# Attention's filling work cut into one small piece per pair of score matmuls, in one PSUM bank, with PV over three banks

**Trace summary.** The page is one execution under the profiler, slowest core; times in us unless marked ns, Lnnn a source line. Parts: engine busy times, 40 slices in busy tenths (PEclk is TensorE's granted clock), DMA queues, the critical chain, the costliest instruction groups (busy, mean ns, idle before and its releaser), DMA issues.

```text
span 1539.1 us, 25354 instructions; the slowest of 8 cores (1532.3 to 1539.1 us)
## 1 busy us (share of the span) xinstructions
PE 1460.5 (95%) x10115; PEld 884.7 (57%) x10115; DVE 707.4 (46%) x979; ACT 455.5 (30%) x795; POOL 69.7 (5%) x97
## 2 busy tenths in 40 slices
PE   5789899899879998999999999999999999999996
PEld 2344444567658665666654466664456665446655
DVE  2166377634455548444442244443234444223477
ACT  3256351377763222222210022220012222002244
POOL 1112110000000000000000000000000000000000
PEclk9899999999989999999999999999999999999999
DMA  9886314301407622253234442524444424255205
GB/s 217 155 192 170 79 32 91 56 1 38 102 1 189 114 56 55 56 101 65 55 69 82 93 86 55 97 42 82 75 90 77 89 42 83 53 100 108 56 13 207
DMA packets 44117, 131.74 MB, mean 86 GB/s; under 512 B 3809, under 2 KB 15074, under 8 KB 43874
## 3 DMA queue, kind: packets, MB, share of 16 engines
q0 software_dynamic: 23856, 90.44, 32.1%
q1 hardware_dynamic: 19858, 38.63, 7.8%
q10 hardware_dynamic: 288, 1.05, 0.4%
HBM read 212.16 MB, written 8.39 MB: 143 GB/s over the span
## 4 chain that ended last, share of the span: by engine, by line
PE 88%; DMA 4%; DVE 4%; issue 2%; ACT 1%; SPq 0%; DVEq 0%; ACTq 0%; POOL 0%; POOLq 0%
PE psum L213 87%; DMA arena<-xT_own 2%; DVE arena L235 2%; ACT arena L229 1%; DVE arena L241 1%; DMA arena<-xT_oth 1%; PE psum L217 1%; DMA arena<-rope 1%; DVE arena L907 0%; DVE arena L239 0%; DVE arena L257 0%; SPq L260 0%; DVE arena L252 0%; DVEq L1418 0%; DVEq L173 0%
## 5 line engine op out<-in xcount | busy, mean ns | idle before, releaser
L213 PE MATMUL psum<-arena 128*128 128x344 bf16 (+8 forms) x9881 | 1451.7, 307 | 67.2 <-ACT arena L229 19.9
L213 PEld LDWEIGHTS psum<-arena 128*128 128x128 bf16 x9881 | 869.3, 98 | 631.5 <-issue 97.0
L241 DVE SCALAR_TENSOR_TENSOR arena<-psum,arena 128x1026 f32<-128x1026 f32 (+1 forms) x208 | 248.8, 1203 | 352.1 <-ACT arena L229 331.8
L229 ACT ACTIVATE arena<-psum,arena 128x1026 f32<-128x1026 f32 (+6 forms) x127 | 130.0, 1026 | 761.0 <-PE psum L213 760.3
L235 DVE TENSOR_TENSOR arena<-psum,arena 128x512 f32<-128x512 f32 (+8 forms) x250 | 163.4, 658 | 284.9 <-PE psum L213 222.2
L229 ACT ACTIVATE arena<-arena 128x4 f32<-128x4 f32 (+11 forms) x284 | 156.8, 566 | 203.9 <-DVE arena L235 137.5
L229 ACT ACTIVATE arena<-psum 128x1024 bf16<-128x1024 f32 (+5 forms) x271 | 170.6, 665 | 108.7 <-PE psum L213 71.0
L235 DVE TENSOR_TENSOR arena<-arena 128x256 f32<-128x256 f32 (+10 forms) x265 | 168.7, 666 | 41.4 <-ACT arena L229 17.3
L245 DVE TENSOR_SCALAR arena<-arena 128x1024 bf16<-128x1024 f32 (+5 forms) x49 | 33.5, 705 | 69.1 <-DMA arena<-xT_own 38.6
L241 DVE SCALAR_TENSOR_TENSOR arena<-arena 128x342 bf16<-128x342 f32 (+4 forms) x100 | 55.5, 602 | 4.7 <-ACT arena L229 3.0
L260 POOL DMA_DIRECT2D arena<-wup x22 | 16.4, 743 | 561.3 <-PE psum L213 540.6
(11 more groups left out here) (22 smaller groups left out, 16.5 us busy)
## 6 DMA issues: line engine op xcount, KB each, us to landing
arena<-wup POOLq DMA_DIRECT2D x22, 2048.0 KB, 14.3
arena<-wdn POOLq DMA_DIRECT2D x12, 1536.0 KB, 10.6
arena<-xT_nat SPq DMA_DIRECT2D x16, 513.0 KB, 12.6
arena<-win POOLq DMA_DIRECT2D x4, 2048.0 KB, 26.3
arena<-xT_oth SPq DMA_DIRECT2D x16, 512.0 KB, 5.4
arena<-wout POOLq DMA_DIRECT2D x4, 2048.0 KB, 21.2
arena<-xT_own SPq DMA_DIRECT2D x14, 513.0 KB, 11.4
y<-arena SPq DMA_DIRECT2D x12, 384.0 KB, 3.0
```

The lines of the kernel that those rows point to most:

```text
L213: return S_.op("pe", lambda e: e.matmul(out, lhsT, rhs, start=start, stop=stop, skip_group_check=skip), reads, writes)
L229: return S_.op("act", lambda e: e.activation(out, in_, func, **kw), reads, writes)
L241: return dve(lambda e: e.scalar_tensor_tensor(out, in0, scalar, in1, op0, op1), reads, writes)
```

**Old kernel.**

| what | value |
|---|---|
| time, median of three runs | 1540.74 us (1540.3 to 1612.31) |
| time of the profiled execution | 1540.67 us |
| its span, slowest core | 1539.1 us (all cores 1532.3 to 1539.1) |
| TensorE busy | 1460.5 us, 95% |
| VectorE busy | 707.4 us, 46% |
| ScalarE busy | 455.5 us, 30% |
| chain that ended last | TensorE 88%, DMA 4%, VectorE 4% |
| mean granted TensorE clock | 0.985 |
| attention, 310 to 460 us: 64 matmuls of 128 columns | 4.2 us busy |
| 56 transposes of 128 columns | 5.6 us busy |
| 28 copies of 257 columns out of PSUM (VectorE) | 12.5 us busy, 0.448 us each |
| 4 copies of 1,024 columns out of PSUM, 4 squares of the same (VectorE) | 4.9 us and 4.9 us busy |

**Reference program.**

```python
def attend_block(qblk):                      # 8 query heads, 2 kv heads, head size 128
    s = jnp.einsum('bqkgd,bskd->bkgqs', qblk, k).astype(jnp.float32) * scale
    p = jax.nn.softmax(s, axis=-1).astype(v.dtype)
    return jnp.einsum('bkgqs,bskd->bqkgd', p, v)
...
def fourier_group(f, w_fmix):                # 8 groups of 128 channels
    fg = f.reshape(B, S, FOURIER_GROUPS, FOURIER_GROUP_DIM).astype(jnp.float32)
    spec = jnp.fft.fft2(fg, axes=(1, 3), norm='ortho').real.astype(f.dtype)
    return jnp.einsum('bsgc,gcd->bsgd', spec, w_fmix).reshape(B, S, FOURIER_WIDTH)
...
a_out = rmsnorm(attention_group(q, k, v), attn_out_g[l])
f_out = rmsnorm(fourier_group(f, w_fmix[l]), fourier_out_g[l])
mix = jnp.concatenate([a_out, f_out], axis=-1)
h = h + jnp.einsum('bse,ed->bsd', mix, w_out[l])
u2 = rmsnorm(h, norm2_g[l])
up = depthwise_conv_centred(jnp.einsum('bsd,df->bsf', u2, w_up[l]), conv_w[l], conv_b[l])
gate, val = up[..., :D_FF], up[..., D_FF:]
h = h + jnp.einsum('bsf,fd->bsd', jax.nn.silu(gate) * val, w_down[l])
return rmsnorm(h, final_g)
```

**Change tried.** The filling work becomes a queue of pieces, and every step of the loop takes one of them (two in the first two steps). A Fourier unit is two pieces of two matmuls, a set of eight transposes two pieces, the halo's steps two to eight pieces. All pieces share PSUM bank 7, and a new unit takes it over when the last one has been copied out. PV takes banks 4, 5 and 6 in rotation, two for each head; each is divided by its sums and copied out on its own, and the squares for the norm are put two steps later. The four early Fourier output tiles are built in halves of 512 channels (four pieces, two copies), and start at step 73 in place of 100, with the halo's pieces between them; the loads that were issued at step 99 are issued at step 70. Behind the loop only calls are adapted. `halo_pv`, `halo_f` and `atail` are cut up in the same manner as the functions shown.

```diff
         scale = 1.0 / float(np.sqrt(HD))
         zb = [0]
+        zbanks = [7]
 
         def z_bank():
-            b = 6 + zb[0] % 2
+            b = zbanks[zb[0] % len(zbanks)]
             zb[0] += 1
             return b
...
         def z_unit(g, par, a):
-            def go():
-                b = z_bank()
+            st = {}
+
+            def part(ts):
+                if 0 in ts:
+                    st["b"] = z_bank()
+                b = st["b"]
                 rank = par == 0 and a == 0
-                for t in range(4):
+                for t in ts:
                     ap, key = fold_at(par, a, t, g)
                     mm(ps(b, NF), ap, csf[:, 2 * par + a, t, :], t == 0, t == 3 and not rank,
                        [key, ("CSF", 0)], [("ps", b)])
+                if 3 not in ts:
+                    return
                 if rank:
                     mm(ps(b, NF), f_lo[0:1, 4, g * 128:(g + 1) * 128], rkt[0:1, :], False, True,
                        [("f_lo", 4, g // 4), ("rkt", 0)], [("ps", b)])
                 copy_any(1, ZT[:, a, g, par:2 * NF:2], ps(b, NF), [("ps", b)], [("ZT", a, g, par)])
-            return go
+            return [lambda: part((0, 1)), lambda: part((2, 3))]
+
+        def tr_parts(src, skey, evict):
+            st = {}
+
+            def part(hs_):
+                if 0 in hs_:
+                    st["b"] = z_bank()
+                pb = ps_bf(st["b"], 1)
+                for h in hs_:
+                    tr(pb[:, h * 128:(h + 1) * 128], src[:, h * 128:(h + 1) * 128], ident,
+                       [skey] + KI, [("ps", st["b"])])
+                if 7 in hs_:
+                    evict(pb.rearrange("p (h t) -> p h t", t=128), ("ps", st["b"]))
+            return [lambda: part((0, 1, 2, 3)), lambda: part((4, 5, 6, 7))]
 
...
         def halo_s():
-            b = z_bank()
-            for kv in range(2):
-                for sc in range(16):
+            st = {}
+
+            def part(i):
+                if i == 0:
+                    st["b"] = z_bank()
+                b = st["b"]
+                for kv, sc in [(u // 16, u % 16) for u in range(8 * i, 8 * i + 8)]:
                     c = (kv * 16 + sc) * 8
                     mm(ps(b)[:, c:c + 8].rearrange("p (h t) -> p h t", t=2), kT[:, kv, sc * 128:(sc + 1) * 128],
                        qT[:, 4 * kv:4 * kv + 4, 1024:1026], True, True,
                        [("kT", sc), ("qT", kv, 8)], [("ps", b)])
-            act(PTh, ps(b, 256), AF.Exp, [("ps", b)], [("PTh", 0)], scale=scale)
+                if i == 3:
+                    act(PTh, ps(b, 256), AF.Exp, [("ps", b)], [("PTh", 0)], scale=scale)
+            return [lambda i=i: part(i) for i in range(4)]
 
...
         for g in range(8):
             for a in range(2):
                 for par in range(2):
-                    fill.append(z_unit(g, par, a))
-        fill.extend([halo_s, halo_pv, halo_tr, halo_f, halo_ss])
+                    fill.extend(z_unit(g, par, a))
+        nop = lambda: None
+        halo = [halo_s(), halo_pv(), [halo_tr] + halo_f(), [halo_ss, nop, nop, nop]]
+        later = collections.defaultdict(list)
+        B3 = (4, 5, 6)
 
         pairs = [(q0, h, sp) for q0 in (0, 512) for h in range(NH) for sp in range(8)]
 
 
         def pv_pair(p):
             q0, h, sp = pairs[p]
-            for j in range(2):
+            n = p // 8
+            bk = (B3[2 * n % 3], B3[(2 * n + 1) % 3])
+            order = [(j, tl) for j in range(2) for tl in range(4)]
+            if sp == 0:
+                order = [(j, tl) for u in range(2) for j in range(2) for tl in (2 * u, 2 * u + 1)]
+            for j, tl in order:
                 sc = 2 * sp + j
-                for tl in range(4):
-                    c = (tl % 2) * 129
-                    mm(ps(4 + tl // 2)[:, c:c + 129], PT[p % NP][:, j * 512 + tl * 128:j * 512 + (tl + 1) * 128],
-                       Vaug[:, sc, h // 4, 0:129], sc == 0 and tl % 2 == 0, sc == 15,
-                       [("PT", p % NP), ("V", sc), ("V", 99)], [("ps", 4 + tl // 2)], skip=True)
+                c = (tl % 2) * 129
+                mm(ps(bk[tl // 2])[:, c:c + 129], PT[p % NP][:, j * 512 + tl * 128:j * 512 + (tl + 1) * 128],
+                   Vaug[:, sc, h // 4, 0:129], sc == 0 and tl % 2 == 0, sc == 15,
+                   [("PT", p % NP), ("V", sc), ("V", 99)], [("ps", bk[tl // 2])], skip=True)
             if sp < 7:
                 return
             rl, rlk = stat_slot(4)
             rlkeys = stat_keys(rlk)
-            pv = psum_t[:, 4 * 512:6 * 512].rearrange("p (b c) -> p b c", c=512)[:, :, 0:258].rearrange(
-                "p b (t c) -> p b t c", c=129)
-            pk = [("ps", 4), ("ps", 5)]
-            rl4 = rl.rearrange("p (b t) -> p b t", t=2).unsqueeze(3)
-            recip(rl4, pv[:, :, :, 128:129], pk, rlkeys)
-            tt(O_sb[:, :, h, :].rearrange("p (b t) c -> p b t c", t=2), pv[:, :, :, 0:128],
-               rl4.to_broadcast([128, 2, 2, 128]), ALU.mult, pk + rlkeys, [("O_sb", h)])
-            stt(sqa.rearrange("p (t c) -> p t c", t=4), O_sb[:, :, h, :], 1.0 / 1024.0, O_sb[:, :, h, :], ALU.mult,
-                ALU.mult, [("O_sb", h)], [("sqa", 0)])
-            red(ssh[:, :, h], sqa.rearrange("p (t c) -> p t c", t=4), [("sqa", 0)], [("ssh", h)])
+            for b in range(2):
+                pv = ps(bk[b], 258).rearrange("p (t c) -> p t c", c=129)
+                recip(rl[:, 2 * b:2 * b + 2].unsqueeze(2), pv[:, :, 128:129], [("ps", bk[b])], rlkeys[2 * b:2 * b + 2])
+                tt(O_sb[:, 2 * b:2 * b + 2, h, :], pv[:, :, 0:128],
+                   rl[:, 2 * b:2 * b + 2].unsqueeze(2).to_broadcast([128, 2, 128]), ALU.mult,
+                   [("ps", bk[b])] + rlkeys[2 * b:2 * b + 2], [("O_sb", b, h)])
+
+            def squares():
+                stt(sqa.rearrange("p (t c) -> p t c", t=4), O_sb[:, :, h, :], 1.0 / 1024.0, O_sb[:, :, h, :], ALU.mult,
+                    ALU.mult, [("O_sb", 0, h), ("O_sb", 1, h)], [("sqa", 0)])
+                red(ssh[:, :, h], sqa.rearrange("p (t c) -> p t c", t=4), [("sqa", 0)], [("ssh", h)])
+            if n < 15:
+                later[p + LAG + 2].append(squares)
+            else:
+                squares()
 
...
 
         outp = {}
         OT = [4, 5, 6, 0, 1, 2, 3, 7]
-        ET = [100, 108, 116, 124]
-        NEARLY = len(ET)
-        outb = {t: 6 if i < NEARLY else (0, 4)[(i - NEARLY) % 2] for i, t in enumerate(OT)}
+        NEARLY = 4
+        outb = {t: (0, 4)[(i - NEARLY) % 2] for i, t in enumerate(OT)}
         fnb = {t: 0 if i < NEARLY else (i - NEARLY + 1) % 3 for i, t in enumerate(OT)}
+
+        def out_early(t, it):
+            i0, st = (128 * (t - 4), 1) if t >= 4 else (1 + 128 * (3 - t), 2)
+            sb = {}
+
+            def part(j):
+                if j % 2 == 0:
+                    sb["b"] = z_bank()
+                b = sb["b"]
+                for g in (2 * j, 2 * j + 1):
+                    for a in range(2):
+                        mm(ps(b)[:, (g % 4) * 128:(g % 4 + 1) * 128], ZT[:, a, g, i0:i0 + 128],
+                           AB[:, g, a * st, :], a == 0, a == 1,
+                           [("ZT", a, g, 0), ("ZT", a, g, 1), ("AB", g), ("ABm", g // 2)], [("ps", b)])
+                if j % 2 == 1:
+                    c0 = 256 * (j - 1)
+                    dve(lambda e: e.tensor_copy(fcp[:, c0:c0 + 512], ps(b)), [("ps", b)], [("fcp", j // 2)])
+                if j < 3:
+                    return
+                ms, sk = stat_slot(1)
+                mskeys = stat_keys(sk)
+                fk = [("fcp", 0), ("fcp", 1)]
+                stt(sqj, fcp, 1.0 / 1024.0, fcp, ALU.mult, ALU.mult, fk, [("sqj", 0)] + mskeys, accum=ms)
+                r, rkeys = rstd_from_ms(ms, mskeys, 128, 1)
+                later[it[0] + 2].append(lambda: tsc(f_n[0], fcp, r[:, 0:1], None, ALU.mult, None, fk + rkeys,
+                                                    [("f_n", 0)]))
+            return [lambda j=j: part(j) for j in range(4)]
 
...
-                ms, sk = stat_slot(1)
-                mskeys = stat_keys(sk)
-                dve(lambda e, src=pout: e.tensor_copy(fcp, src), pk, [("fcp", 0)])
-                pout, pk = fcp, [("fcp", 0)]
-                stt(sqj, fcp, 1.0 / 1024.0, fcp, ALU.mult, ALU.mult, pk, [("sqj", 0)] + mskeys, accum=ms)
-            else:
-                ms, mskeys = mean_square(pout, pk, 128, 1024)
+            ms, mskeys = mean_square(pout, pk, 128, 1024)
             r, rkeys = rstd_from_ms(ms, mskeys, 128, 1)
-            if outb[t] == 6:
-                tsc(f_n[0], pout, r[:, 0:1], None, ALU.mult, None, pk + rkeys, [("f_n", 0)])
-                return
             act(f_n[fnb[t]], pout, AF.Identity, pk + rkeys, [("f_n", fnb[t])], scale=r[:, 0:1])
 
...
             for dc in dcs:
                 dma("sp", hT[:, dc, :], x_d[:, dc * NOWN:(dc + 1) * NOWN], [], hkeys(dc, 0, NOWN), f"hx{dc}")
 
+        it = [0]
         for p in range(128 + LAG):
+            it[0] = p
```

(124 more changed lines are left out.)

**Effect.** Change in run time: -0.25%.

The kernel takes 1537.89 us (median) with the change and 1541.26 us without it, measured side by side. The ratio is 0.9975, 95% interval 0.9967 to 0.9984: 3.8 us faster (2.5 to 5.1), where 12 us were forecast. The medians are over all executions; the ratio leaves out the slow ones, in which cores of a die showed a lower granted clock.

What follows compares the result with a forecast made beforehand. Attention was taken as bound by TensorE, with ScalarE also near its limit. Savings of 4.5 us (first half) and 7.5 us (second half) sum to 12 us: 1529 us predicted, range 1520 to 1538 us.

Steps and rivals of the forecast that it cites:

- the price of the single filling bank: In attention: one filling bank is free again about a pair later; only transposed evictions cost, 0.4 us each, 3.2 us.
- First half, steady rounds: Attention's first half: three PV banks remove most of TensorE's 0.5 us wait for VectorE per head, 9 x 0.5, about 4.5 us.
- The start: First Fourier units of attention: no loss forecast; a 257-column copy takes 0.45 us, so the bank is soon free.
- Second half: Attention's last four rounds, 13.4 us each against 9.6 us needed, lose about 15 us; spread filling should gain 7.5 us.
- ScalarE's logarithms: Second half of attention: each still waits for half a copy and a whole square, perhaps 1.0 us for each of four tiles.
- eight transposed evictions in one bank: Second half of attention: evictions of 1.22 us outlast the pair that hides them, 0.4 us each, 3.2 us.
- the clock and other uneven stretches: Second half of attention: some 4 us gained on top of about 3.5 us from the late rounds.
- The strongest way to the other side: Filling in attention: some 45 reuses of the single bank stall TensorE 0.4 us each, 18 us, about 1546 us; no chance given.
- Behind attention: After attention: nothing changes; that part is TensorE's and shifts along with its start.

**Why the prediction was right in direction and wrong in size.**

The forecast was 12 us: 4.5 us in the first half, from a third bank for PV, and 7.5 us in the second half, from filling work spread in small pieces. Measured were 3.8 us, 2.5 to 5.1. The step that failed is the price of the single filling bank: the prediction put it at nothing in the first half and at 3.2 us in the second, and it gave no price to the two pieces in each of the first two steps.

The main cause: the bank that PV won was taken from the filling work, and the single filling bank gave back most of the gain. PV on three banks is worth 7.0 us of attention (178.4 us with two, 171.4 us with three, all else equal). Against that stand two losses. At the start 4.7 us were lost: with a second bank for the first four units attention took 168.4 us (3.1 us less than with the change), and with one piece per step there in place of two it took 166.8 us (another 1.6 us). In the second half the single filling bank cost 3.5 us net: with two filling banks, and PV back on two, from step 74, attention took 167.9 us; with PV on two banks in both kernels the second filling bank is worth 5.3 us there (79.9 to 74.6 us). So attention's median over the eight cores fell by only 0.9 us (172.3 to 171.4 us). The kernel's time is that of its slowest core, where attention fell by 3.4 us (174.8 to 171.4 us); before the change the four cores with the lowest granted clock in the second half (0.937 to 0.945, the others 0.957) took up to 2.5 us longer there than the others, and with the change all had 1.00. That the clock made this difference is not shown by a run of its own.

- **First half, steady rounds: right.** The forecast was 0.5 us per head from three PV banks, 4.5 us in all. Eight pairs (one head) went from 9.85 to 9.31 us, 0.54 us less. That the stretch from the 16th to the 72nd exponential was shorter by just 4.5 us (69.0 to 64.5 us) is in part luck: six steady rounds gave 3.2 us, and 1.3 us came in the last eight pairs (9.9 to 8.6 us), where the queue of pieces had run empty, as two units had been done earlier and one of the halo's steps came later.
- **The start: the term that was missing.** The prediction put no loss here and said that one filling bank is free again about a pair later, from the 0.45 us copy of a Fourier unit. The first four units are another sort: two read-outs, 0.68 and 0.41 us, and they stand behind 2.50 us of the fold's additions (the stage before) on VectorE. TensorE waited 6.8 us there, where it had waited 2.4 us before. The 16th exponential came at 28.9 us in place of 23.0 us, with about two more Fourier units done by then. So the whole of the first half's saving was gone by the 72nd exponential (93.4 us against 92.0 us).
- **The clock at the start.** The granted clock fell to 0.50, the lower of the two levels (1.2 GHz), around TensorE's longest wait of 4.5 us, and came back only when it was busy again:

```profile
290.00:295.00 5.00, 1.44 (x6) 0.56 (x6) 4.17 (x8) 0.37 (x2) 0.00 (x0) 0.76 0.70 119
295.00:300.00 5.00, 3.01 (x18) 1.79 (x19) 2.09 (x5) 1.91 (x2) 0.00 (x0) 0.50 1.04 206
300.00:305.00 5.00, 5.00 (x41) 3.29 (x39) 0.56 (x2) 2.33 (x3) 0.00 (x0) 0.71 0.47 94
```

  These are windows of 5 us on the slowest core with the change: busy time of TensorE, weight loads, VectorE, ScalarE and GpSimd, then clock and DMA. In the busy window from 300 us TensorE still had a mean clock of 0.71. The Trainium skill, "TensorE: Matmul & The Clock Gate", section "What's actually happening", says that the throttled clock is the default and that activity releases it; the trace agrees. Before the change the clock fell there too, but less: its mean over the first 16 exponentials was 0.86 to 0.93 on the eight cores, and 0.82 to 0.83 with the change.
- **Second half: a term mis-sized.** Of some 15 us that it saw lost in four uneven rounds, the prediction kept 7.2 us as waits: 4 us for ScalarE's logarithms and 3.2 us, 0.4 us each, for eight transposed evictions in one bank. TensorE's waits from 380 to 461 us with the change were (engine waits for: us in total, times, longest):

```profile
PE psum L213 <- DVE arena L235: 4.2, 5, 1.5
PE psum L213 <- ACT arena L229: 2.7, 4, 1.0
PE psum L217 <- DVE arena L235: 2.1, 3, 0.9
PE psum L213 <- DVE arena L964: 0.8, 2, 0.4
PE psum L217 <- ACT arena L229: 0.5, 1, 0.5
PE psum L213 <- DVE arena L252: 0.4, 1, 0.4
PE psum L213 <- DVE arena L257: 0.2, 1, 0.2
```

  ScalarE's part came to 3.2 us (2.7 + 0.5), near the forecast. VectorE's came to 7.7 us, more than twice the forecast. Seven waits for whole evictions of transposes, 0.59 to 0.92 us each, make 4.8 us of it, and not 3.2 us; 1.5 us is the halo's sum of squares, behind a square in VectorE's queue, and the rest copies and read-outs that had no term. A set of transposes takes 2.97 us in one bank and 2.22 us (two steps of 1.11 us) in two, so the single bank costs a set 0.75 us. The forecast also added some 4 us for the clock and other uneven stretches; for the clock this counted in part twice, since the rounds of 13.4 us that gave the 15 us are themselves those with the granted clock at 0.83. TensorE's waits changed owner more than they shrank: before, it waited in this stretch 6.6 to 8.7 us for ScalarE and 4.1 to 4.5 us for VectorE, 11 to 13 us on three cores; with the change 10.9 us.
- **The strongest way to the other side**, as the prediction had it, was the single bank stalling TensorE for 0.4 us at each of some 45 reuses, 18 us in all. That is the right suspect with a wrong shape. Fourier units in steady rounds pass without a wait; the loss sits in the four units at the start and the sets of transposes.
- **Halving a long eviction did not help.** With the early evictions read out in two halves the kernel had a ratio of 0.9977 to the kernel before, that of the change (0.9975), as each half then closed a chain of about 1.4 us through the one bank. The Trainium skill, "Perfetto Trace Analysis", section "Optimizing Scalar/DVE Operations", says that breaking up instructions may let work be completed sooner; here it brought 0.24 us for a set (2.97 to 2.73 us), and the second half was 0.5 us longer in the end (78.6 us against 78.1 us). The section "Matmuls" of that page says that independent groups of matmuls should rotate through different PSUM banks so that the read-out of one overlaps the next; the trace agrees, with 5.3 us in the second half from the second bank.
- **Behind attention** nothing of note moved, as forecast: from the end of attention to the last instruction it is 1076.2 us before (462.89 to 1539.1) and 1075.8 us with the change (460.66 to 1536.43).

Not run: two filling banks both at the start and from step 74. If the two add, attention would take about 163 us (166.8 - 3.5), an estimate from the two runs. Between them the single filling bank costs nothing that the traces show: in the steady rounds, from 312 to 380 us, TensorE waited 0.2 us in all.

**What to carry to other kernels.**

A PSUM bank given to one consumer is taken from another: cost both sides, and for the one that is left with a single bank write out the loop of matmuls, semaphore, eviction, next matmuls, and compare it with the work that lies between two uses. Do this for each kind of unit, the odd ones at the start of a stage too, and count what already stands in the evicting engine's queue. Cutting an eviction in two did not help here, since the shorter chain (1.4 us) still did not fit under the step (1.1 us); a second bank broke the chain.

**What the runs showed that was not expected.**

The chain from four transposes (0.38 us) through a 0.69 us eviction to the next transposes took about 1.4 us in one bank, so some 0.3 us of it is neither engine's busy time. PV put back on two banks, with the rest of the change (separate read-outs, their order, small pieces in one bank), was slower (9.97 us for eight pairs) than the kernel before with its joint read-out of both banks (9.85 us); no run says which of these did it. And with the late rounds' clock at 1.00, the eight cores' attention times lay within 0.7 us (171.1 to 171.8 us), where before they spread over 3.0 us (171.8 to 174.8 us).
